# Cross attention on eight cores: the memory's keys and values multiplied through w_xq and w_xo first

### What does this kernel compute?

```python
def memory_cross_attention(xn, mn, w_xq, w_xk, w_xv, w_xo):
    q = (xn @ w_xq).reshape(b, s, 4, 512)          # xn: tokens x 2048
    k = (mn @ w_xk).reshape(b, m, 4, 512)          # mn: 256 memory tokens x 2048
    v = (mn @ w_xv).reshape(b, m, 4, 512)
    scores = einsum('bshd,bmhd->bhsm', q, k) * 512 ** -0.5
    p = softmax(scores, axis=-1)
    o = einsum('bhsm,bmhd->bshd', p, v).reshape(b, s, 2048)
    return o @ w_xo
```

### Which lines change?

For each head, the scores `(xn w_xq) k^T` are computed as `xn (w_xq k^T)`: the 512 features of each head's keys are multiplied with that head's columns of `w_xq` into `mq` (2048 x 4 heads x 256 memory tokens), which needs `w_xq` transposed in memory. The output `(p v) w_xo` is computed as `p (v w_xo)`, with `vo` of 4 heads x 256 memory tokens by 2048 columns. The queries and the separate product of the values are gone. The values' projection of the memory now puts out `v` transposed. All four heads of a token tile are scored together, in two groups of 512 columns. The `mq` groups stand among the mixer's output projection and behind it, the `vo` groups between the scores and among `xo`. The weights of `wo`, `mq` and `vo` come as 24 tiles of 1 MB through four buffers.

```diff
-    for cg in range(4):
-        for n in N8:
-            order.append(("wo", cg, n, 0))
-            wide(("wo", cg, n, 1), *([(0, ("n1", ("xat", n))), (2, ("n2", ("xat", n)))] if cg == 3 else []))
-    for hd in range(4):
-        for half in range(2):
-            for fc in range(4):
-                late = []
-                if fc == 3:
-                    for j in range(4):
-                        n = half * 4 + j
-                        late += [(1 + j, ("xs", hd, n)), (2 + j, ("sm", hd, n)), (3 + j, ("xt", hd, n))]
-                    late += [(7, ("xp", hd, dc, half)) for dc in range(4)]
-                wide(("xq", hd, fc, half), *late)
-    rest()
-    for cg in range(4):
-        for n in N8:
-            wide(("xo", cg, n), *([(0, ("n1", ("ffn", n))), (2, ("n2", ("ffn", n)))] if cg == 3 else []))
+    mqs = [("mq", hd, dp) for hd in H4 for dp in N8]
+    for cg in range(3):
+        for part in range(2):
+            for n in N8:
+                wide(("wo", cg, n, part))
+                if n % 2 and cg + part:
+                    wide(mqs.pop(0))
+    for n in N8:
+        order.append(("wo", 3, n, 0))
+        wide(("wo", 3, n, 1), (0, ("n1", ("xat", n))), (2 if n < 6 else 6 if n == 6 else 9, ("n2", ("xat", n))))
+    for key in mqs:
+        wide(key)
+    rest()
+    for n in N8:
+        wide(("xs", n, 0))
+        wide(("xs", n, 1), (0, ("sm", n)), (2 if n < 7 else 6, ("xt", n)))
+    for k in N8:
+        wide(("vo", 0, k))
+    rest()
+    for cg in range(2):
+        for n in N8:
+            wide(("xo", cg, n))
+            wide(("vo", cg + 1, n))
+    for k in N8:
+        wide(("vo", 3, k))
+    for n in N8:
+        order.append(("xo", 2, n))
+        wide(("xo", 3, n), (0, ("n1", ("ffn", n))), (2, ("n2", ("ffn", n))))
...
+    ring = [("wo", 0, 0), ("wo", 0, 1)]
+    for k in range(4):
+        ring += [("mq", k // 2, k % 2), ("wo", 1 + k // 2, k % 2)]
+    ring += [("mq", 2, 0), ("wo", 3, 0), ("wo", 3, 1), ("mq", 2, 1), ("mq", 3, 0), ("mq", 3, 1)]
+    ring += [("vo", cg, hp) for cg in range(4) for hp in range(2)]
...
+                elif kind == "mq":
...
+                    for d in range(2):
+                        for fc in range(4):
+                            db = dp % 4 * 2 + d
+                            mm = pe.matmul(psum[B.bank(key)][:, d * 256:(d + 1) * 256],
+                                           lhsT=wb[:, fc, db * 128:(db + 1) * 128], rhs=kTm[:, hd * 4 + fc, :],
+                                           start=fc == 0, stop=fc == 3)
...
+                elif kind == "xs":
+                    n, pair = key[1:]
+                    pe.wait_ge(*B.emptied(("mq", 3, 7)))
+                    pe.wait_ge(*B.emptied(("nt", ("xat", n), 1)))
+                    group(key, [(xaT[:, kc, n * 128:(n + 1) * 128], mq[:, kc, pair * 512:(pair + 1) * 512])
+                                for kc in range(16)])
...
+                elif kind == "vo":
...
+                    group(key, [(vTm[:, hd * 4 + fc, mb * 128:(mb + 1) * 128], wb[:, hd % 2 * 4 + fc, :])
+                                for fc in range(4)])
                 elif kind == "xo":
...
+                    group(key, [(PT[n // 4][:, k, n % 4 * 128:(n % 4 + 1) * 128], vo[:, k, cg * 512:(cg + 1) * 512])
+                                for k in N8])
```

More of the change, by code:

```diff
@@ L119, in build_program @@
     w_out = din("w_out", [128, 16, D])
-    w_xq = din("w_xq", [128, 16, D])
+    w_xqT = din("w_xqT", [128, 16, D])
     w_xo = din("w_xo", [128, 16, D])
@@ L164, in build_program @@
     xna = [sb(MISC + 4 * KB * i, "xna%d" % i, [D], BF16) for i in range(2)]
-    PT = [sb(MISC + 2 * KB * i, "PT%d" % i, [2, 512], BF16) for i in range(2)]
-    pexp = [sb(MISC + 4 * KB + KB * i, "pexp%d" % i, [256]) for i in range(2)]
-    pn = [sb(MISC + 6 * KB + 512 * i, "pn%d" % i, [256], BF16) for i in range(2)]
+    pn = [sb(MISC + 2 * KB * i, "pn%d" % i, [8, 128], BF16) for i in range(2)]
     A, F, W, KV, MN, S, T = 12 * KB, 44 * KB, 76 * KB, 108 * KB, 124 * KB, 132 * KB, 196 * KB
@@ L173, in build_program @@
     qT = sb(F, "qT", [16, 1024], BF16)
+    mq = sb(A, "mq", [16, 1024], BF16)
+    xaT = sb(F, "xaT", [16, 1024], BF16)
+    vo = sb(F, "vo", [8, D], BF16)
     w8 = [sb(W + 8 * KB * i, "w8_%d" % i, [16, 256], BF16) for i in range(4)]
+    wmq = [sb(W + 8 * KB * i, "wmq%d" % i, [4, 1024], BF16) for i in range(4)]
+    wo8 = [sb(W + 8 * KB * i, "wo8_%d" % i, [8, 512], BF16) for i in range(4)]
     w16 = [sb(W + 16 * KB * i, "w16_%d" % i, [16, 512], BF16) for i in range(2)]
@@ L178, in build_program @@
     kTm = sb(KV, "kTm", [16, 256], BF16)
-    vm = sb(KV + 8 * KB, "vm", [2, D], BF16)
+    vTm = sb(KV + 8 * KB, "vTm", [16, 256], BF16)
+    PT = [sb(KV, "PT0", [8, 512], BF16), sb(MN, "PT1", [8, 512], BF16)]
     tabP = [sb(MN + 4 * KB * i, "tabP%d" % i, [1024]) for i in range(2)]
@@ L219, in build_program @@
     gbuf = sb(T, "gbuf", [D])
-    gffn = sb(MN, "gffn", [D])
-    qTh = [sb(MN, "qTh0", [4, 1024], BF16), sb(T, "qTh1", [4, 1024], BF16)]
+    gffn = sb(T, "gffn", [D])
+    pexp = [sb(T + 4 * KB * i, "pexp%d" % i, [4, 256]) for i in range(2)]
     ut = [sb(KV + 4 * KB * i, "ut%d" % i, [16, 128], BF16) for i in range(NU)]
@@ L323, in build_program @@
         wide(("y", st, i), (0, ("gelu", st, i)), (3, ("ymul", st, i)), (4, ("yf", st, i)), (5, ("ss", st, i)))
-        order.append(("mk" if u < 8 else "mv", u % 8, 0))
-        wide(("mk" if u < 8 else "mv", u % 8, 1))
+        order.append(("mk", u, 0))
+        wide(("mk", u, 1))
     rest()
     order.append(("lrs",))
-    for cg in range(4):
-        for n in N8:
-            order.append(("wo", cg, n, 0))
-            wide(("wo", cg, n, 1), *([(0, ("n1", ("xat", n))), (2, ("n2", ("xat", n)))] if cg == 3 else []))
-    for hd in range(4):
-        for half in range(2):
-            for fc in range(4):
-                late = []
-                if fc == 3:
-                    for j in range(4):
-                        n = half * 4 + j
-                        late += [(1 + j, ("xs", hd, n)), (2 + j, ("sm", hd, n)), (3 + j, ("xt", hd, n))]
-                    late += [(7, ("xp", hd, dc, half)) for dc in range(4)]
-                wide(("xq", hd, fc, half), *late)
-    rest()
-    for cg in range(4):
-        for n in N8:
-            wide(("xo", cg, n), *([(0, ("n1", ("ffn", n))), (2, ("n2", ("ffn", n)))] if cg == 3 else []))
+    mqs = [("mq", hd, dp) for hd in H4 for dp in N8]
[18 more added lines that the diff above has]
+    for cg in range(2):
+        for n in N8:
+            wide(("xo", cg, n))
[5 more added lines that the diff above has]
+        wide(("xo", 3, n), (0, ("n1", ("ffn", n))), (2, ("n2", ("ffn", n))))
     for cg in range(4):
@@ L366, in build_program @@
         for u in (2 * i, 2 * i + 1):
[L367 to L371, removed]
+            tiles.append((("m", u), w_mem[u], w8[3], (3,), ("mk", u, 1)))
+    ring = [("wo", 0, 0), ("wo", 0, 1)]
[3 more added lines that the diff above has]
+    ring += [("vo", cg, hp) for cg in range(4) for hp in range(2)]
+    for i, (kind, a, b) in enumerate(ring):
+        if kind == "mq":
+            src, last = w_xqT[:, 4 * a:4 * a + 4, b * 1024:(b + 1) * 1024], ("mq", a, 4 * b + 3)
+        else:
+            src = (w_out if kind == "wo" else w_xo)[:, 8 * b:8 * b + 8, a * 512:(a + 1) * 512]
+            last = ("wo", a, 7, b) if kind == "wo" else ("vo", a, 4 * b + 3)
+        tiles.append(((kind, a, b), src, (wmq if kind == "mq" else wo8)[i % 4], (i % 4,), last))
+    for c in range(4):
+        tiles.append((("pq", c), w_pq[:, :, c * 512:(c + 1) * 512], w16[c % 2], (c % 2 * 2, c % 2 * 2 + 1),
+                      ("pq", c, 3, 1)))
     tile_buf = {t[0]: t[2] for t in tiles}
@@ L392, in build_program @@
     B = Banks(nc, es)
-    turn = {3: 0, 6: 0, "xs": 0}
+    turn = {3: 0, 6: 0}
     def wide_plan(key, over):
@@ L400, in build_program @@
         kind = key[0]
-        if kind in ("k", "v", "q", "g", "x", "y", "mk", "mv", "xq", "xp"):
+        if kind in ("k", "v", "q", "g", "x", "y", "mk"):
             wide_plan(key, 3)
-        elif kind in ("wo", "xo", "pq"):
+        elif kind in ("wo", "mq", "xs", "vo", "xo", "pq"):
             wide_plan(key, 6)
@@ L421, in build_program @@
             B.plan(key, {"sA": 3, "sB": 4, "sC": 5}[kind])
-        elif kind == "xs":
-            B.plan(key, 3 + turn["xs"] % 3)
-            turn["xs"] += 1
         elif kind == "xt":
-            B.plan(key, 6 + key[2] % 2)
+            B.plan(key, 6 + key[1] % 2)
     for u in range(256):
@@ L611, in lru_sum @@
             mm.then_inc(B.filled(("ss", st, c))[0])
[L613 to L620, removed]
         def mixing():
@@ L649, in mixing @@
                           psum[B.bank(key)][:, 0:256])
[L650 to L654, removed]
                 elif kind == "wo":
                     cg, n, part = key[1:]
-                    wb = weights(("wo", cg))
+                    wb = weights(("wo", cg, part))
```

(91 more changed lines are left out.)

### What did one profiled run look like?

The page is one execution under the profiler, slowest core; times in us unless marked ns, Lnnn a source line. Parts: engine busy times, 40 slices in busy tenths (PEclk is TensorE's granted clock), DMA queues, the critical chain, the costliest instruction groups (busy, mean ns, idle before and its releaser), DMA issues.

```text
span 3526.7 us, 46074 instructions; the slowest of 8 cores (3510.8 to 3526.7 us)
## 1 busy us (share of the span) xinstructions
PE 3071.2 (87%) x15800; PEld 1463.8 (42%) x15800; DVE 1565.3 (44%) x4231; ACT 1417.1 (40%) x1651; POOL 155.7 (4%) x245
## 2 busy tenths in 40 slices
PE   3777899998989989988888888897679999999998
PEld 2333344444444444433433434443234444444443
DVE  2545555554432230487778678762012222222224
ACT  4556455555054141278777777786110000000002
POOL 0000000000000000000000000000000000000000
PEclk9889999999999999999999999998899999999999
DMA  7445455656743465548657746777874676566644
GB/s 174 84 85 82 70 90 89 94 87 107 146 68 61 63 153 72 105 82 137 93 117 129 134 98 111 134 131 154 180 227 104 167 170 143 125 160 167 160 85 138
DMA packets 310561, 420.92 MB, mean 119 GB/s; under 512 B 156096, under 2 KB 239040, under 8 KB 293056
## 3 DMA queue, kind: packets, MB, share of 16 engines
q0 software_dynamic: 125856, 223.36, 40.4%
q1 hardware_dynamic: 184480, 194.61, 20.6%
HBM read 557.40 MB, written 83.89 MB: 182 GB/s over the span
## 4 chain that ended last, share of the span: by engine, by line
PE 62%; DVE 16%; DMA 7%; ACT 7%; issue 6%; another core or an unknown queue 1%; DVEq 1%; ACTq 0%; SPq 0%; POOLq 0%
PE ps L533 59%; DMA act_d<-hs 4%; DVE hot L1280 3%; DVE hot L1278 3%; DMA grow<-gate_d 1%; PE ps L540 1%; DVE xc L1084 1%; PE ps L709 1%; ACT xna L775 1%; DMA w<-peer_w_q 1%; DVE scr L1204 1%; DMA w<-w_out 1%; DVE vals L1202 1%; DVE vals L1212 1%
## 5 line engine op out<-in xcount | busy, mean ns | idle before, releaser
L533 PE MATMUL ps<-xnT,ut 128*128 128x512 bf16 x4096 | 958.3, 391 | 48.1 <-ACT hs L931 34.5
L533 PE MATMUL ps<-vt,wch 128*128 128x512 bf16 x4096 | 885.8, 379 | 22.0 <-DVE wch L1306 19.6
L959 ACT CAST gst<-ps 128x512 bf16<-128x512 f32 x256 | 617.8, 2496 | 35.4 <-PE ps L709 35.4
L533 PEld LDWEIGHTS ps<-xnT,ut 128*128 128x128 bf16 x4096 | 401.6, 100 | 514.0 <-issue 102.7
L533 PEld LDWEIGHTS ps<-vt,wch 128*128 128x128 bf16 x4096 | 400.9, 98 | 506.9 <-issue 25.4
L533 PE MATMUL ps<-xnT,w 128*128 128x512 bf16 x2560 | 572.7, 381 | 3.8 <-ACT kTm L760 1.5
L1326 DVE TENSOR_TENSOR hacc<-ps,hacc 128x512 f32<-128x512 f32 x256 | 174.4, 690 | 546.0 <-PE ps L533 546.0
L967 ACT ACTIVATE junkv<-hacc 128x2048 bf16<-128x2048 f32 x8 | 15.3, 1908 | 890.8 <-DVE hacc L1326 890.8
L533 PEld LDWEIGHTS ps<-xnT,w 128*128 128x128 bf16 x2560 | 247.0, 98 | 297.3 <-issue 17.8
L1278 DVE TENSOR_SCALAR hot<-iota,slotT 128x128 bf16<-128x128 bf16 x1024 | 254.3, 248 | 170.8 <-PE ps L709 136.3
L931 ACT ACTIVATE hs<-ps 128x512 bf16<-128x512 f32 x256 | 168.6, 661 | 379.0 <-PE ps L533 242.3
(11 more groups left out here) (188 smaller groups left out, 2136.3 us busy)
## 6 DMA issues: line engine op xcount, KB each, us to landing
ut<-peer_u POOLq DMA_DIRECT2D x128, 512.0 KB, 6.8
vt<-peer_v POOLq DMA_DIRECT2D x32, 2048.0 KB, 14.9
act_d<-hs SPq DMA_DIRECT2D x128, 256.0 KB, 6.0
gate_d<-gst SPq DMA_DIRECT2D x8, 4096.0 KB, 41.3
wch<-act_d SPq DMA_DIRECT2D x8, 4096.0 KB, 30.5
grow<-gate_d SPq DMA_DIRECT2D x32, 1024.0 KB, 12.1
w<-w_ret POOLq DMA_DIRECT2D x24, 1024.0 KB, 11.1
xs<-xw SPq DMA_DIRECT2D x16, 1024.0 KB, 5.9
```

The costliest lines, as they stand in the source:

```text
L533: mm = pe.matmul(dst, lhsT=lhsT, rhs=rhs, start=i == 0, stop=i == last)
L959: act.copy(out=gst[n % 2][:, :, 4 * j:4 * j + 4].rearrange("p i t -> p t i"), in_=psum[B.bank(key)][:, :].rearrange("p (t i) -> p t i", t= ...
```

### What were the times without the change?

| what | value |
|---|---|
| time, median of 2 runs | 3529.2 us (3526.89 to 3531.51) |
| profiled execution: its time, its span | 3528.27 us, 3526.7 us |
| spans of the 8 cores | 3510.8 to 3526.7 us |
| granted TensorE clock of the cores | 0.954 to 0.957 of full |
| TensorE matmuls busy | 3071.2 us, 87% |
| VectorE, ScalarE busy | 1565.3 us (44%), 1417.1 us (40%) |
| chain that ended last, by engine | PE 62%, DVE 16%, DMA 7%, ACT 7%, issue 6% |

### What did the forecast say?

TensorE was taken to bound the stages the change touches. 85 us from fewer matmuls plus 8 from softmax waits, less 5 (additions), 4 (key groups) and 4 (loads), gave 80 us off: 3449 us, between 3424 and 3472.

### Did it help?

The edit saved 2.3% of the run time.

| | before | changed |
|---|---|---|
| time, median | 3528.74 us | 3447.9 us |
| ratio | | 0.9769 (95%: 0.9758 to 0.978) |
| spans of the 8 cores in the profiled execution | 3510.8 to 3526.7 us, mean 3518.8 | 3433.5 to 3447.0 us, mean 3441.1 |
| granted clock of the cores | 0.954 to 0.957 | 0.953 to 0.956 |
| TensorE matmuls busy | 3071.2 us | 2985.6 us |

The kernel is 81 us faster, 2.3%. In some executions, of either kernel, the cores of a die show a lower granted clock and take longer; the ratios leave these out. The clock of the compared executions is the same, so the difference is work and waits.

A forecast was written before the change was run, and what follows sets the result against it.

The forecast's parts named there:

- 384 fewer matmuls at 0.22 us: Attention's products on TensorE: 768 matmuls of 512 columns instead of 1152, 85 us off, all on the path.
- 8 us of softmax waits: Between last query group and output projection: an estimated 8 of 14.5 us are softmax waits, covered by eight value groups.
- 5 us for the second addition of VectorE: Norm before the expert stage: two half-depth additions per token tile, 8 x 0.69, give back 5 us.
- VectorE's pace: Norm before the expert stage: VectorE sets the pace, 5.85 us a token tile with one 0.69 us addition.
- 4 us for the key groups ahead of the scores: Behind the attention's norm: VectorE must evict the keys' groups before any score starts, about 4 us given back.
- 4 us of waits for loads: Weight ring of 24 tiles: 12.4 us a 1 MB tile, two needed in most blocks, tight, 4 us given back.
- The strongest way to the slower side: Weight ring does not keep up: some 20 tiles show half of an 11 us load, 110 us added, 3559 us.

### Why was the prediction right, and what it mis-sized?

The kernel took 3447.9 us, 2.3% less than before; 3449 was forecast, between 3424 and 3472, with 0.68 for faster by over 2%. The main cause of the outcome is the one named: the two new products need 768 matmuls' worth of 512 columns where the old attention needed 1152, and this part of the kernel is paced by TensorE. Between the start of the mixer's output projection and the expert stage, in the mean of the eight cores, TensorE's busy time fell by 83.4 us (502.6 to 419.2), its idle time rose by 4.8 us, and that stretch became 78.6 us shorter, all of the gain there is to within 1 us.

Step by step:

- Forecast: 384 fewer matmuls at 0.22 us, 85 us, all on the path. This held. Issuing the 128 matmuls of values times w_xo twice made the part behind the mixer's projection 27.5 us longer (median of the cores), 0.215 us each, so 384 are 83 us. With only the keys' half of the change, 192 matmuls more than the whole, the kernel took 3478.9 us, and that part was 40 us longer. The Trainium skill states, in "TensorE: Matmul & The Clock Gate", under "Wait — 56ns, not 53.3ns?", that back-to-back matmuls of 512 columns start 215.7 ns apart at the full clock. This trace agrees, with 27.5 us for 128 of them.
- Forecast: 8 us of softmax waits are covered. This held. The traces show 7.5 us of waits for the softmax and its evictions before, in the mean of the cores, and none after.
- Forecast: 5 us for the second addition of VectorE in each tile of the norm before the experts. The mechanism held, the size was a little high. The step of that chain went from 5.85 to 6.46 us a tile, 4 us in all, and with the additions set apart it is 5.85 again. TensorE's waits at this norm grew by 3.1 us in the mean. The chain is not VectorE's alone, as "VectorE's pace" has it: in each step VectorE waits some 2.9 us for ScalarE's squares and statistics.
- Forecast: 4 us for the key groups ahead of the scores. This did not come. The last eviction of the key products cost TensorE 1.2 us, but its waits at the norm ahead of the scores fell from 16.0 to 13.8 us in the mean, so the place as a whole gained 1 us. The evictions of the value products, for which the forecast had no term, cost 2.2 us.
- Forecast: 4 us of waits for loads, as the ring of 1 MB tiles is tight. The mechanism was right, the size too small. Such waits were 7.9 us in the mean of the cores (6.0 to 10.2) where the kernel before had 1.3, so 6.6 more, and where TensorE had stood still for about 4 us or more its clock came back late (1.6 to 2.9 us more each time). The forecast priced one tile at half of a 2 MB load, 12.4 us, as if loads came one by one; two tiles become free at nearly the same moment and are asked for together, and of the first such pair w_out's landed 18 us later and w_xqT's 25, while the DMA engines also brought slices of x. The Trainium skill's "DMA: Bandwidth & Descriptors" gives, under "Measured (HBM→SBUF, 128 partitions, SWDGE, issued from GpSimd)", 6.15 us for 1 MB with the pair's other core idle, counted as the time in which the transfer keeps the DMA engines busy. Here the median from issue to landing was 13.8 to 17.9 us for a tile of 1 MB, which is read as 2 MB of float32, with all cores at work; the measurement decides.

So the nearness of the forecast to the time is luck in part. In the mean of the cores the loads cost 2.6 us more than said, the evictions of the value products 2.2, and the matmuls and the softmax gave 2 less; against that, the place ahead of the scores came out 5 us better and the norm before the experts 2. These errors cancel. The mean of the cores fell by 78 us, and 81 is the difference of the slowest cores.

The strongest way to the slower side, that the ring does not keep up and 20 of its tiles show half of their load, 3559 us, did not come: in the changed kernel at most four tiles of 24 are waited for on a core, none longer than 5 us. With the key groups moved to the end of each block, none of the eight cores waited for w_xqT (in an earlier execution one still did, 3.1 us), and nothing was won that the times could tell (3445.2 against 3448.6 us on the same chip; the mixer's output projection 2 us shorter), since waits for the slices of x took their place. That points to what the DMA engines bring in that time as the limit, and not to the place of a group; less load traffic there was not tried.

### What carries over to other kernels?

Where a chain of products ends on a short side (here 256 memory tokens against 1024), count the matmuls of each way to set the brackets, and multiply the short side through the weights first if TensorE paces the stage; the count times the pace of one matmul gave the gain to a few us. Less work on TensorE over the same bytes of weights brings the loads closer to the edge, so price a load by the moment at which its buffer comes free and by what else is under way then, not by its own duration. When a wait for one load is taken away, look whether the sum of all such waits fell, on all cores.

### What did the runs show of the hardware?

After a wait of 4.8 us for a load, which ended at 930.75 us, TensorE's granted clock was 0.66 from 929 to 933 us and 0.89 from there to 936, that is, part of the time at 1.2 GHz instead of 2.4, and 1.00 again from there. Eight matmuls of 256 columns took 1.86 us instead of 0.87, and the 16 of 512 columns behind them 4.05 instead of 3.45: some 1.6 us on top of the wait. On another core, after a wait of 3.9 us, the eight took 1.03 us and the 16 behind them 5.15, 1.9 us in all, and on a third, after 4.2 us, 1.87 and 5.38, 2.9 us. After waits of 1.0 and 1.2 us on two other cores the eight took 1.03 us, and the 16 behind them ran at the full pace.

The part without loads on its path takes 297.9 to 298.1 us on 15 of the 16 cores of two executions, and 299.1 on one. The part ahead of it, with the ring's loads, ranges from 151 to 165 us by core in the same kernel. It is not the only part that varies: from the first to the last matmul of the expert stage with `ut` the cores took 1192.1 to 1200.7 us.

The same DMA load has no fixed duration: the eight tiles of w_xqT, 1 MB each, took from 10.0 to 25.3 us from issue to landing on one core.
